# A ring of eight gathered rows in place of four, with gathers issued one tile sooner

## What was changed

The ring has eight places. Four stay where they were (three in `h`, one in `s_more_row`), and the four new ones lie where the value weights `w_hi` (second half) and `w_lo` are written later, behind the last dot product. The number of tiles by which gathers are issued ahead is 4 in place of 3. The number of gathers and dot products and their order stay.

```diff
-U_RING = 4
+U_RING, U_AHEAD = 8, 4
...
-        more_rows = sb("s_more_rows", [P, U_RING - (TB - 1), D])
-        rows = [h[:, s, :] for s in range(TB - 1)] + [more_rows[:, s, :] for s in range(U_RING - (TB - 1))]
+        more_row = sb("s_more_row", [P, 1, D])
...
+        late_rows = nc.alloc_sbuf_tensor_at("s_late_rows", [P, U_RING - TB, D], F32, offset=w_at + UR * DT * 4)
+        rows = [h[:, s, :] for s in range(TB - 1)] + [more_row[:, 0, :]] + [late_rows[:, s, :] for s in range(U_RING - TB)]
...
-                        return before + max(0, min(count, (n - start + 3) * count // (end - start)))
+                        return before + max(0, min(count, (n - start + U_AHEAD) * count // (end - start)))
```

## What the kernel has to compute

```python
q = (xt @ wq).reshape(PEER_BLOCK, PEER_HEADS, 2, PEER_HALF)
s1 = einsum("thd,kd->thk", q[:, :, 0], sub_k1)
s2 = einsum("thd,kd->thk", q[:, :, 1], sub_k2)
v1, i1 = top_k(s1, 16)
v2, i2 = top_k(s2, 16)
...
top, pos = top_k(cand, 16)
eidx = take_along_axis(cidx, pos, axis=-1)
g = softmax(top, axis=-1)
u = expert_u[eidx]
act = gelu(einsum("td,thkd->thk", xt, u), approximate=False)
return einsum("thk,thkd->td", act * g, expert_v[eidx])
```

## Where the time went without the edit

| | before |
|---|---|
| time, median of 3 runs | 1698.07 us (1695.35 to 1701.96) |
| the profiled execution | 1690.67 us |
| its span | 1688.9 us |
| PE busy | 1605.9 us (95%) |
| DVE busy | 1170.9 us (69%) |
| POOL busy | 1077.1 us (64%) |
| ACT busy | 620.7 us (37%) |
| score matmuls (L1284), idle of PE before them | 21.5 us |

### Profiler output for the unedited kernel

The page is one execution under the profiler, slowest core; times in us unless marked ns, Lnnn a source line. Parts: engine busy times, 40 slices in busy tenths (PEclk is TensorE's granted clock), DMA queues, the critical chain, the costliest instruction groups (busy, mean ns, idle before and its releaser), DMA issues.

```text
span 1688.9 us, 26197 instructions
## 1 busy us (share of the span) xinstructions
PE 1605.9 (95%) x9085; PEld 1454.5 (86%) x9085; DVE 1170.9 (69%) x2513; ACT 620.7 (37%) x919; POOL 1077.1 (64%) x550
## 2 busy tenths in 40 slices
PE   7999878999799989999999999799999999999988
PEld 5799747877799988999999999788888888888878
DVE  6772574300879999958999996267667677577656
ACT  3133464211233323255555555323333333333331
POOL 5453303463368776867666665678888888889833
PEclk9999989999899999999999999999999999999989
DMA  5221103320368877858999998999999999999931
GB/s 197 75 85 66 53 36 116 150 75 25 115 212 306 282 251 244 274 194 317 341 341 352 333 350 296 323 348 346 370 350 367 355 354 361 360 354 357 374 144 44
DMA packets 172513, 417.74 MB, mean 247 GB/s; under 512 B 13088, under 2 KB 97696, under 8 KB 167328
## 3 DMA queue, kind: packets, MB, share of 16 engines
q1 hardware_dynamic: 133856, 257.52, 43.2%
q0 software_dynamic: 36864, 134.23, 22.2%
q10 hardware_dynamic: 1728, 25.17, 3.9%
HBM read 360.25 MB, written 56.62 MB: 247 GB/s over the span
## 4 chain that ended last, share of the span: by engine, by line
PE 55%; DVE 9%; issue 7%; DMA 1%; POOL 1%; SPq 1%; ACT 0%; DVEq 0%; POOLq 0%; ACTq 0%
PE s_psum L1330 29%; PE s_psum L1284 17%; PE s_psum L1310 5%; DVE h L1457 1%; PE s_psum L196 1%; DVE s_besti L1495 1%; DVE s_gtile L1489 1%; DVE s_besti L1486 1%; PE s_psum L197 1%; PE s_psum L198 1%; DVE s_gtile L1483 1%; DVE s_gtile L1492 1%; DMA s_gtile<-in_v_t,s_v_row 1%; POOL s_lo L1233 0%; DMA s_raw<-in_v_t 0%
## 5 line engine op out<-in xcount | busy, mean ns | idle before, releaser
L1233 POOL TENSOR_TENSOR s_lo<-s_raw,s_hi 128x1024 fp32r<-128x1024 f32 x224 | 538.1, 2403 | 225.5 <-ACT s_hi L1366 221.7
L1284 PE MATMUL s_psum<-hn_hi,s_hi 128*128 128x384 f32 x1024 | 351.1, 343 | 21.5 <-POOL s_lo L1233 21.4
L1366 ACT CAST s_hi<-s_raw 128x1024 fp32r<-128x1024 f32 x256 | 267.3, 1047 | 252.0 <-PE s_psum L1330 168.0
L1284 PE MATMUL s_psum<-hn_lo,s_hi 128*128 128x384 f32 x1024 | 345.6, 338 | 0.0
L1284 PE MATMUL s_psum<-hn_hi,s_lo 128*128 128x384 f32 x1024 | 345.5, 337 | 0.0
L1330 PE MATMUL s_psum<-s_hi,s_whi 128*128 128x512 f32 x768 | 299.9, 390 | 9.9 <-DVE s_wlo L1615 9.9
L1330 PE MATMUL s_psum<-s_lo,s_whi 128*128 128x512 f32 x768 | 299.7, 390 | 0.0
L1330 PE MATMUL s_psum<-s_hi,s_wlo 128*128 128x512 f32 x768 | 299.7, 390 | 0.0
L1267 POOL DMA_INDIRECT s_gtile<-in_v_t,s_v_row x128 | 212.6, 1661 | 25.0 <-issue 22.9
L1284 PEld LDWEIGHTS s_psum<-hn_hi,s_hi 128*128 128x128 f32 x1024 | 195.2, 191 | 24.7 <-POOL s_lo L1233 24.6
L1284 PEld LDWEIGHTS s_psum<-hn_lo,s_hi 128*128 128x128 f32 x1024 | 195.2, 191 | 0.0
(11 more groups left out here) (295 smaller groups left out, 2797.9 us busy)
## 6 DMA issues: line engine op xcount, KB each, us to landing
s_raw<-in_u_t SPq DMA_DIRECT2D x128, 512.0 KB, 4.9
s_raw<-in_v_t SPq DMA_DIRECT2D x128, 512.0 KB, 7.1
act_scratch<-s_acts SPq DMA_DIRECT2D x128, 192.0 KB, 4.5
gate_scratch<-s_gtile ACTq DMA_DIRECT2D x12, 2048.0 KB, 10.4
scores<-act_scratch SPq DMA_DIRECT2D x32, 768.0 KB, 7.0
scores<-gate_scratch SPq DMA_DIRECT2D x32, 768.0 KB, 10.2
m_w_raw<-in_w_in SPq DMA_DIRECT2D x11, 1024.0 KB, 4.8
m_w_raw<-in_w_q SPq DMA_DIRECT2D x8, 1024.0 KB, 4.8
```

The costliest lines, as they stand in the source:

```text
L1233: pool.tensor_tensor(lo[:, s, :], raw[:, s, :], hi[:, s, :].bitcast(F32), ALU.subtract).then_inc(lo_ready[s], 1)
L1284: last = pe.matmul(psU[:, s % 2, :], uu[:, s, d * P:(d + 1) * P], hh[:, d, P:T], start=(n == 0 and d == 0), stop=(n == 2 and d == DC - 1))
L1366: act.copy(hi[:, s, :], raw[:, s, :]).then_inc(hi_ready[s], 1)
```

## A guess before measuring

The prediction took TensorE to bound the kernel where the change acts. It summed 0.5 us won and 3.1 us lost, less a little, to about 2 us more than before: 1700 us, range 1693 to 1706.

## Timing with the edit

New time over old: 0.9954, so close to no change.

The changed kernel took 1687.6 us, the median of 7 runs (1683.78 to 1691.61), against 1695.35 us for the kernel before in the same rounds (1693.61 to 1701.96, 7 runs). The ratio is 0.9954, 95% interval 0.9938 to 0.9970: faster by 7.8 us, with 5.1 to 10.5 us inside the interval.

What follows compares the result with a forecast made beforehand.

Steps and rivals of the forecast that it cites:

- The waits for a place in the ring go: Scores ahead of tile 63: stalls and the lower clock behind them cost 20.6 us; eight places remove nearly all of it.
- One new stand at the first gather: Tile 11's low part starts behind the first gather, whose row numbers come late: a new TensorE stall of 4.3 us.
- Little of it lies on the path: ScalarE may not pass tile 63 until VectorE ends four retrievals; tile 66 starts at about 741.4 in place of 741.9.
- The date itself stays: End of VectorE's four retrievals, which ScalarE awaited until 735.95 us: VectorE was full and hardly waited for gathers, so unchanged.
- a little: In the sum: a small, unsized deduction from the loss if VectorE ends sooner beside an idle GpSimd.
- Coming back from the standstill costs about 3 us: Tile 66, after TensorE stands some 15 us: slow return, as tile 0 took 7.3 us; 3.1 us lost.
- The feared case: Clock charges TensorE's long stand at the earlier rate: some 10 us, about 1708 us; slower by over 0.5% had chance 0.07.
- The sum: Whole kernel: 0.5 us won and 3.1 lost, less a little if VectorE ends sooner: about 2 us more, 1700 us.

## Looking back

### Why the prediction was wrong, and where it was right

The forecast was 1700 us, 1693 to 1706, and the kernel took 1687.6. TensorE finished tile 63 16 us sooner, but it then had to stand until VectorE was done with its four retrievals (the search for each token's experts), and only about 4 us were kept: that is the main cause of the small gain. The step that failed is that VectorE's date would stay where it was; its retrievals became 4.5 us shorter, and that is where the kept time comes from. Of the distance to 1700 us, 2.7 us lie in the time before, which was 1698.07 us when the forecast was made and 1695.35 us in the rounds of the result.

**The waits for a place in the ring go: right.** GpSimd waited for dot products 24.6 us for the places in `h` and 17.2 us for the fourth; with eight places 3.6 us is left in all. TensorE had waited 12.4 us in eight pieces for low parts, and 8.2 us more were lost behind them (tile 63 came 20.6 us later than 63 tiles at 4.16 us would), with a granted clock down to 0.91. With the change it works without a gap from 520 to 720 us, at clock 1.00.

**One new stand at the first gather: right in kind, too small in cost.** GpSimd comes to the first gather before its row numbers exist and holds the next low part back. The forecast was a stand of 4.3 us and nothing for the slow return behind it. In the first trace tile 11 came 12.7 us after tile 10 in place of 4.16, so the stand cost 8.6 us: 6.7 of idling and 1.9 behind it. In the second trace it cost 6.1 us: 4.26 of idling, as forecast, and again 1.9 behind it. The idling differs because tile 0 ended at 446.99 us in the one and at 449.47 in the other (450.95 in the trace of before), while the row numbers came at the same time (491.59 and 491.64 us). Tile 63 ended at 717.62 and 717.68 us against a forecast of 717.5: it hangs on the row numbers and not on tile 0. That it came so close is partly luck, as tile 11 began 1.5 us sooner than forecast and took 1.9 us longer.

**Little of it lies on the path: right, and this is the main cause of the small outcome.** TensorE has tile 63 done 16 us sooner, but ScalarE may not go on until VectorE has ended all four retrievals: its wait there grew from 0.56 to 10.5 us. Two runs show it. With VectorE's retrievals shortened by about 20 us, and TensorE's work as it was, the kernel took 1676.23 us, ratio 0.9877 to the kernel before against 0.9954 with the change alone. With the eight places but the first stand 4 us smaller, it took 1691.7 us, ratio 0.9967 (0.9950 to 0.9983), no faster than the changed kernel: here TensorE's time ahead of that date was worth nothing.

**The date itself stays, because VectorE was full and hardly waited for gathers: this step failed.** The exponential, ScalarE's first work behind that wait, came at 729.93 us in place of 735.95. Of these 6.0 us, 2.4 are an earlier start of the first retrieval; from that start on the retrievals took 294.3 and 293.3 us in two traces of the changed kernel, against 297.7 to 300.3 us in five of the kernel before. The forecast had allowed for this, but only "a little", under 1 us in its sum, and "beside an idle GpSimd"; GpSimd was not idler (207.5 us busy between 480 and 760 us, 204.3 before). VectorE's waits for gathered rows did stay (10.2 us between 480 and 735 us, 10.5 before). It was busy otherwise, but part of its busy time was waiting inside instructions. In the kernel before, two of the four copies of 128x2048 scores took 4.1 us in place of 1.23. Here is one, with GpSimd beside it (timeline of the kernel before, about 585 us), and then its twin in the changed kernel:

```profile
584.57 1.05 POOL L1242 DMA_INDIRECT h<-in_u_rows,s_u_row  x1 [0.16 <-issue]
585.05 4.09 DVE L1479 COPY s_gtile<-scores 128x2048 f32 x1 [0.47 <-issue]
585.65 2.40 POOL L1233 TENSOR_TENSOR s_lo<-s_raw,s_hi 128x1024 fp32r<-128x1024 f32 x1
...
589.19 0.29 DVE L1483 MAX8 s_gtile<-s_gtile 128x8 f32<-128x128 f32 x1
```

```profile
584.40 1.82 POOL L1244 DMA_INDIRECT s_late_rows<-in_u_rows,s_u_row  x1 [0.16 <-issue]
584.87 1.23 DVE L1481 COPY s_gtile<-scores 128x2048 f32 x1 [0.47 <-issue]
...
586.14 0.29 DVE L1485 MAX8 s_gtile<-s_gtile 128x8 f32<-128x128 f32 x1
...
586.25 2.40 POOL L1235 TENSOR_TENSOR s_lo<-s_raw,s_hi 128x1024 fp32r<-128x1024 f32 x1
```

The starts of the copies part the four retrievals. These are the second and the fourth in the kernel before, and then in the changed kernel:

```profile
507.98 1.23 DVE L1479 COPY s_gtile<-scores 128x2048 f32 x1 [0.24 <-DVE s_dots L1567]
...
662.85 4.12 DVE L1479 COPY s_gtile<-scores 128x2048 f32 x1 [0.43 <-issue]
```

```profile
506.39 1.23 DVE L1481 COPY s_gtile<-scores 128x2048 f32 x1 [0.24 <-DVE s_dots L1569]
...
659.71 1.23 DVE L1481 COPY s_gtile<-scores 128x2048 f32 x1 [0.43 <-issue]
```

The third and the fourth retrieval, which lose the long copy, took 74.8 and 70.2 us in place of 77.8 and 73.1, so they are shorter by the 2.9 us of a copy each. The first and the second took 0.8 and 1.4 us more.

In the first of the two timelines at 585 us the copy ends 1.1 us after GpSimd's low part, as if it had run only then: it stood through the rest of the gather (0.57 us) and the whole low part (2.40 us), and 0.57, 2.40 and 1.1 make its 4.1. In the second the copy goes through at full pace, and it is GpSimd's gather that stretches, to 1.82 us from 1.05, ending 0.12 us after the copy. The Trainium skill, "SBUF — State Buffer", section "Who interferes with whom", says that a VectorE `copy` in its two-port mode and a GpSimd instruction can't hold the port pair they share at once, and that the one that issues first keeps it for its whole instruction while the other blocks fully. These traces agree that one stands while the other works. They do not agree that the first to start goes first: by the starts in the profile the gather was 0.47 to 0.48 us ahead of the copy both times, and the low part that the copy sat through started 0.60 us after it. The measurement decides, and what sets the order stays open. The difference in the copies is 5.7 us (9.4 and 3.7 us in the first traces), against 3.6 us on the retrievals there and 4.5 in the means. All six traces with four places have the two long copies, and none of the five with eight places has one. That the change does this by moving GpSimd's turns is argued from the timelines; no run changed the copies alone. With four places and the earlier issue the long copies stayed, and with eight places and the issue as before they went, so they follow the places and not the issue.

**Coming back from the standstill costs about 3 us: right, at the upper end of what was measured.** Tile 66 began at 735.39 us, not 741.4, since the date had moved; TensorE had stood for 9.5 us, not 15. From its first matmul to its activation it took 7.1 us, 2.9 more than the 4.16 of the steady pace; in the second trace of the changed kernel it took 5.9, 1.7 more. The granted clock was 0.87 between 720 and 760 us, where it had been 1.00. The Trainium skill, "TensorE: Matmul & The Clock Gate", section "What's actually happening", says that the clock has two levels, 1.2 and 2.4 GHz, and falls to the lower one when TensorE idles; a tile at 7.1 in place of 4.16 us behind a stand of 9.5 us agrees. The feared case, 10 us lost here, did not come: the loss grew far less than the length of the stand. A stand of 6.7 us cost 1.9 us on top, one of 9.5 us 2.9 or 1.7, and one of 13.7 us, with the eight places and the issue as before, 2.9. Eight stands of 12.4 us in all had cost 8.2.

**The sum.** The forecast was 0.5 us won and about 3 lost, 2 us more than before; measured are 7.8 us less. With the date as it came, the first value matmul, the start of the stage behind the scores, comes 3.5 us sooner in the mean of the traces (655.6 and 659.2 us after the first retrieval begins). That is what the traces show of the measured 7.8 us (5.1 to 10.5 in the interval). The first retrieval also begins 1.8 us earlier in the mean (436.2 and 438.0), in code that the change does not touch; whether that belongs to it is open. The rest is not placed: what follows the first value matmul took between 592.4 and 600.1 us from one execution to the next, whatever the kernel, and was longer by 3 us, not shorter, in the two traces of the changed kernel. As wholes the traces differ by 2.3 us only, and both executions traced of the changed kernel (1691.61 and 1692.66 us) were slower than its median of 1687.6. So it is explained why most of TensorE's time was lost and why some gain was left; 2.5 to 4.3 us of the 7.8 are not.

### What to carry to other kernels

When a stall is removed ahead of a meeting of two engines, price the other engine's chain up to that meeting first: here 16 us of TensorE's time came back and about 4 were kept. A busy engine is not an engine whose date is fixed; look in its rows for one shape with two durations, since the longer one may hold a wait that a change next door can take away or bring. Gathers issued in order on the engine that also feeds TensorE should not come up before their addresses exist: that one wait held everything behind it, and cost TensorE 6 to 9 us, which counted for nothing here only because TensorE had them to spare.

### What the runs showed of the hardware

A copy of 128x2048 f32 on VectorE took 1.23 us, with GpSimd at work beside it or not, or 4.09 to 4.15 us beside GpSimd, and all of it is booked as busy time. A shift of 128x128 integers took 0.22 us or 3.10 us in the same kernel. Which engine goes first is settled by very little: in both timelines above the gather starts 0.47 to 0.48 us ahead of the copy, and yet once GpSimd ran on through two instructions and once the copy went through. What decides it is not seen in the traces. It repeats: the long copies stood in the third and fourth retrieval in every trace with four places.

In the kernel before, four of the five traces agree within 0.2 us on the 298 us of the retrievals, while what follows the first value matmul moved by 7 us between the same executions; a change of a few microseconds in the scores is read far better from the stretch itself than from the time of the whole.
